# A prompt-attention tile with two key blocks, handled branch by branch instead of with both branches in a bank

## Chip, core and metric

The kernel runs on one core of a Trainium2 chip. The metric is device time in microseconds (us) of one execution; a profile is one execution recorded by the hardware profiler. The core's engines work side by side, each through its own list of instructions in order, and wait for one another by semaphores: TensorE (PE, with its weight loads shown apart as PEld), VectorE (DVE), ScalarE (ACT), GpSimd (POOL), and SyncE (SP), which issues nearly all DMAs. Matrix products land in PSUM, which has 8 banks of 128 x 512 fp32 values. Only PE writes products there; DVE and ACT copy them out; POOL works in SBUF.

## What is computed

A two-layer decode step with 512 prompt tokens and 8 samples of 4 new tokens. Layer 0 mixes tokens by a gated MLP in chunks; layer 1 is attention with three branches (compressed keys, selected blocks, window); each layer has a SwiGLU feed-forward part. The part that matters here is the attention of the prompt rows, with 16 heads of 64 over 4 key-value heads. Cut to its core:

```
def masked_softmax(s, mask):
    s = jnp.where(mask, s, -jnp.inf)
    m = jnp.max(s, axis=-1, keepdims=True)
    m = jnp.where(jnp.isfinite(m), m, 0.0)
    e = jnp.where(mask, jnp.exp(s - m), 0.0)
    return e / jnp.maximum(jnp.sum(e, axis=-1, keepdims=True), 1e-30)

def nsa_mixer(xn, pos, w_in, q_norm, w_out, branches):
    ...
    o_cmp, o_slc, o_win = branches(q_n, rope(q_n, pos))
    o = (gates[..., 0:1] * o_cmp.astype(jnp.float32) + gates[..., 1:2] * o_slc.astype(jnp.float32)
         + gates[..., 2:3] * o_win.astype(jnp.float32))
    return o.astype(xn.dtype).reshape(B, T, N_HEADS * HEAD_DIM) @ w_out
```

With 512 prompt keys in 8 blocks and the top 16 taken, the selected branch sees every causal key, and so does the window of 512. Both branches are therefore dense causal attention, over their own keys and values.

## The kernel before, in words

The prompt's queries form 4 tiles of 128 rows. The tile at index qt sees qt + 1 key blocks of 128. A **unit** u is one query tile with two heads (one in each half of the partitions, called g2 = 0 and 1); there are PAIRS = 32 units. They run from the largest tile down: units 0 to 7 have four key blocks, 8 to 15 three, 16 to 23 two, 24 to 31 one. Each unit has two branches br (selected 0, window 1); v = 2u + br numbers unit and branch together, so there are 64 v.

For each v the steps are:

- *scores* (PE): one product per head; the second operand already carries the sign, so that a minimum serves as the maximum.
- *mask and minimum* (DVE): the causal mask is added on the diagonal block, then a reduction over the keys gives the row's minimum.
- *exponentials* (ACT), with the row's sum as a by-product, written to the SBUF buffer PB.
- *reciprocal* of the sums (DVE), and *scaling* of the exponentials by it and by the gate (POOL, line 2762).
- *turning* (PE, line 1231): 128 x 128 transposes of the scaled values into banks 5 to 7, which are used in rotation; turning number n waits until number n - 3 has been copied out.
- *copies* of the turned values to PTs in SBUF, by ACT and DVE.
- *weighing* (PE, lines 1246 and 1251): products with the values, both branches and the compressed branch summed in bank 4, then a copy by ACT to oT (*heads*, line 1864).

There are two forms of this, and WIDE is the unit at which one gives way to the other.

**Branch by branch** (u < WIDE). `scores(v)` (line 1203) fills banks 2br and 2br + 1, one head in each, and waits until the exponentials of the same branch of the unit before have read them. DVE runs `maxima(v)` (2581, 2582) for each branch, ACT runs `exps(v)` (1847) for each branch, two activations of (qt + 1) x 128 columns each. Each (v, g2) is turned into a bank of its own, so a unit has four turnings on three banks. ACT copies head half g2 = 0 (1878), DVE half 1 (2594). The turning follows one unit behind the scores, the weighing two.

**Both branches in a bank** (u >= WIDE). `narrow_scores(u)` (1214) puts both branches of a head into one bank, at columns 0 and 256, and uses two banks for one unit and two for the next. DVE has one mask and one minimum for the unit (2602, 2603); ACT has four exponentials (1857). The turnings of both heads of a branch share a bank, and ACT (1870) and DVE (2616) each copy one whole bank of 512; in the last tile a unit fills one bank, copied by DVE alone. The turning follows two units behind the scores, the weighing three.

The order on each engine is written out by loops over u. PE's loop body is: scores, weighing, turning. ACT's is: exponentials of branch 0, heads, copy of branch 0, exponentials of branch 1, copy of branch 1, in the first form; and heads, copy, four exponentials in the second. DVE's is: reciprocal of the unit before, mask and minimum for each branch, copy, reciprocal, copy, in the first form.

Of the kernel before, what the change touches and what calls it, by code (L numbers as in the profile page):

```python
# [150 lines left out]
def build_program(nc, x_prompt, x_sample, cache_kv_cmp, cache_kv_slc, state_kv_win, page_table,  # L151
# [263 lines left out]
    PAIRS = QT * NH // 2  # L415
# [6 lines left out]
    def head(p, g2, r):  # L422
        return (2 * p + g2) * R + r

    WIDE = PAIRS // 2
    LAST_TILE = 3 * PAIRS // 4
    WSTEPS = 2 * WIDE

    def weighed_in(u):

        return u - 2 if 2 <= u < WIDE + 2 else u - 3 if WIDE + 3 <= u < PAIRS + 3 else None

    def turned_in(u):

        return u - 1 if 1 <= u <= WIDE else u - 2 if WIDE + 2 <= u < PAIRS + 2 else None

    def turn_number(v, g2):

        u, br = v // 2, v % 2
        if u < WIDE:  # L440
            return 2 * v + g2
        return 2 * WSTEPS + (2 * (u - WIDE) + br if u < LAST_TILE else 2 * (LAST_TILE - WIDE) + u - LAST_TILE)

    TURNS_SPLIT = 2 * WSTEPS + 2 * (LAST_TILE - WIDE)

# [2349 lines left out]
```

## Time and profile before

| | us |
|---|---|
| median of 3 runs | 1559.05 |
| lowest and highest | 1557.52, 1560.67 |
| the profiled execution | 1554.97 |
| its span in the trace | 1553.1 |
| PE busy in the span | 1515.4 (98%) |
| DVE, ACT, POOL busy | 1052.7, 643.1, 94.5 |

The profiler's records cover the span; the execution's own time has a little more around it. Times in the views are microseconds from the start of the span. Matmuls overlap in PE's pipeline, so that two rows in a row may overlap by some hundredths; the chain of waits counts each piece from where it takes over. A row of the timeline ends in square brackets if its engine stood idle before it, with the idle time and the engine and line that ended it. The prompt attention described above lies between about 928 and 1075 us; its unit 16 begins at 1018.55.

### The profile page before, as it was taken

What the parts mean: (1) busy time and instruction counts of PE and PEld (TensorE: products, weight loads), DVE (VectorE), ACT (ScalarE), POOL (GpSimd) and SP (SyncE); (2) the same over time, 40 slices, a digit from 0 to 9 for tenths busy, and PEclk for the clock granted to TensorE, in tenths of its full rate; (3) what the DMA queues carried; (4) which work ended last, traced back from release to release, by engine and by line L of the source; (5) the groups of instructions that cost most, each with busy time, mean ns of one, the idle gap of its engine ahead of it and who ended that gap; (6) DMA issues with size and microseconds to landing.
All of it is one profiled execution on the core that took longest, in us unless ns stands there. A gap on an engine that the chain in (4) does not pass through costs nothing.

```text
span 1553.1 us, 31096 instructions
## 1 busy us (share of the span) xinstructions
PE 1515.4 (98%) x12766; PEld 1435.1 (92%) x12766; DVE 1052.7 (68%) x1566; ACT 643.1 (41%) x1107; POOL 94.5 (6%) x155
## 2 busy tenths in 40 slices
PE   7999999999999999999999898999899999999998
PEld 7999999999999999999999766776699999999998
DVE  5337754358977869757256787877667969678952
ACT  6335321233333324335343667777553324333421
POOL 0000000000000000000000124554000000000000
PEclk9999999999999999999999999999999999999999
DMA  5248322332132323232224604104542222323231
GB/s 171 82 151 269 109 63 81 99 97 93 55 109 68 123 82 109 69 121 83 88 81 149 177 20 150 56 1 137 137 110 86 91 87 86 113 69 122 77 104 69
DMA packets 135819, 157.14 MB, mean 101 GB/s; under 512 B 11802, under 2 KB 119634, under 8 KB 135282
## 3 DMA queue, kind: packets, MB, share of 16 engines
q1 hardware_dynamic: 135618, 155.42, 31.7%
q8 instruction: 86, 1.41, 0.4%
q14 instruction: 35, 0.29, 0.1%
q10 hardware_dynamic: 80, 0.02, 0.0%
HBM read 149.58 MB, written 14.16 MB: 105 GB/s over the span
## 4 chain that ended last, share of the span: by engine, by line
PE 88%; DVE 7%; ACT 3%; issue 1%; DMA 0%; POOL 0%; DVEq 0%; SPq 0%; ACTq 0%
PE PS L718 40%; PE PS L957 21%; PE PS L748 10%; PE PS L1231 2%; PE PS L1246 2%; PE PS L1148 2%; PE PS L1203 1%; PE PS L755 1%; DVE wl L1972 1%; PE PS L1111 1%; PE PS L912 1%; PE PS L1214 1%; PE PS L1266 1%; PE PS L1366 0%; PE PS L1309 0%
## 5 line engine op out<-in xcount | busy, mean ns | idle before, releaser
L1477 ACT ACTIVATE wh<-raw 128x2048 fp32r<-128x2048 f32 (+2 forms) x90 | 143.5, 1594 | 227.2 <-PE PS L718 140.2
L1972 DVE TENSOR_TENSOR wl<-raw,wh 128x2048 fp32r<-128x2048 f32 (+2 forms) x90 | 170.1, 1890 | 53.7 <-ACT wh L1477 53.6
L2026 DVE TENSOR_TENSOR hT<-PS,hT 128x544 f32<-128x544 f32 (+1 forms) x104 | 75.1, 722 | 135.0 <-PE PS L718 134.4
L957 PE MATMUL PS<-opL,whA 128*128 128x272 f32 x512 | 148.5, 290 | 0.0
L957 PE MATMUL PS<-opH,whA 128*128 128x272 f32 x512 | 147.7, 288 | 0.3 <-DVE wlB L2279 0.3
L957 PE MATMUL PS<-opH,wlA 128*128 128x272 f32 x512 | 147.7, 288 | 0.0
L718 PE MATMUL PS<-act0h,wh 128*128 128x272 f32 x640 | 133.3, 289 | 0.4 <-DVE sg L2171 0.4
L718 PE MATMUL PS<-act0l,wh 128*128 128x272 f32 x640 | 132.2, 288 | 0.0
L718 PE MATMUL PS<-act0h,wl 128*128 128x272 f32 x640 | 132.1, 288 | 0.0
L748 PE MATMUL PS<-wh,act0h 128*128 128x256 f32 x448 | 128.4, 287 | 0.0
L748 PE MATMUL PS<-wh,act0l 128*128 128x256 f32 x448 | 126.3, 282 | 0.0
L748 PE MATMUL PS<-wl,act0h 128*128 128x256 f32 x448 | 126.3, 282 | 0.0
L957 PE MATMUL PS<-opL,whB 128*128 128x272 f32 x384 | 111.4, 290 | 0.0
L957 PE MATMUL PS<-opH,wlB 128*128 128x272 f32 x384 | 110.7, 288 | 0.0
L957 PE MATMUL PS<-opH,whB 128*128 128x272 f32 x384 | 110.6, 288 | 0.0
L718 PEld LDWEIGHTS PS<-act0h,wh 128*128 128x128 f32 x640 | 100.0, 188 | 0.7 <-issue 0.5
L718 PEld LDWEIGHTS PS<-act0l,wh 128*128 128x128 f32 x640 | 100.0, 188 | 0.0
L718 PEld LDWEIGHTS PS<-act0h,wl 128*128 128x128 f32 x640 | 99.9, 188 | 0.0
L957 PEld LDWEIGHTS PS<-opH,whA 128*128 128x128 f32 x512 | 96.5, 189 | 0.8 <-DVE wlB L2279 0.8
L957 PEld LDWEIGHTS PS<-opH,wlA 128*128 128x128 f32 x512 | 96.4, 188 | 0.0
L957 PEld LDWEIGHTS PS<-opL,whA 128*128 128x128 f32 x512 | 96.1, 188 | 0.0
L718 PE MATMUL PS<-f1h,wl 128*128 128x272 f32 x448 | 92.7, 288 | 0.0
(400 smaller groups left out, 3876.7 us busy)
## 6 DMA issues: line engine op xcount, KB each, us to landing
raw<-in_ffn_w_gate SPq DMA_DIRECT2D x44, 512.0 KB
raw<-in_ffn_w_up SPq DMA_DIRECT2D x44, 512.0 KB
raw<-in_a_w_in SPq DMA_DIRECT2D x32, 512.0 KB
raw<-in_ffn_w_down SPq DMA_DIRECT2D x64, 256.0 KB
raw<-in_a_w_out SPq DMA_DIRECT2D x16, 512.0 KB
crows<-in_cache_kv_cmp SPq DMA_DIRECT2D x32, 256.0 KB, 2.9
cache<-in_state_kv_win SPq DMA_DIRECT2D x8, 1024.0 KB, 7.3
out_kv_win_sample<-in_state_kv_win SPq DMA_DIRECT2D x8, 1016.0 KB
```

Of the source, the lines that this page charges most:

```text
L718: mm = pe.matmul(PS[:, 4 * ps + 2 * mt + h, 0:HALF], W[:, rs, k, mt * P:mt * P + P], Xp[:, k * T + h * HALF:k * T + h * HALF + HALF], star ...
L748: mm = pe.matmul(PS[:, 4 * ps + t // 2, t % 2 * CW:t % 2 * CW + CW], Xp[:, a:a + P], W[:, rs, k, :], start=(k == 0 and W is wh and Xp is x ...
L755: mm = pe.matmul(PS[c:c + 32, 4 * r + 2, 0:CW], few[:, k, :], raw[:, r, k, :], start=(k < 4), stop=(k >= 4))
L912: pe.matmul(PS[:, 4 + 2 * mt, ch * P:ch * P + P], vt[:, ch, f0:f0 + P], wsT[:, g, :], start=False, stop=(ch == QT - 1))
L957: mm = pe.matmul(PS[:, bank, 0:HALF], w, X[:, x, k, :], start=(k == 0 and not last and X is opH), stop=(k == 3 and last))
L1111: tr = pe.transpose(PS[:, 2 * (m % 2) + p, pg * P:pg * P + P], rows, ident)
L1148: mm = pe.matmul(PS[:, 4 + y % 2, 0:n], W2[:, y % 2, l, :], x[:, :, l, :], start=(l == 0), stop=(l == 7))
L1231: tr = pe.transpose(PS[:, 5 + n % 3, c0 + kt * P:c0 + kt * P + P], probs_at(v, g2)[:, kt * P:kt * P + P], ident)
L1246: mm = pe.matmul(PS[64 * g2:64 * g2 + 64, 4, 0:P], kvtok[:, kt, c0:c0 + HD], turned_at(v, g2)[:, kt * P:kt * P + P], start=(br == 0 and kt ...
L1477: act.activation(wh[:, rs, 0:kn, :], raw[:, rs, 0:kn, :], ACT.Copy).then_inc(w_hi, 1)
L1972: dve.tensor_tensor(wl[:, rs, 0:kn, :], raw[:, rs, 0:kn, :], wh[:, rs, 0:kn, :].bitcast(F32), ALU.subtract).then_inc(w_ready, 1)
L2026: dve.tensor_tensor(h, psum_u(s, mt), h, ALU.add).then_inc(free[s], 1)
```

## The change

One number is changed, the unit at which the first form gives way to the second. It was 16, the first unit with two key blocks, and becomes 24, the first unit with one.

```
-    WIDE = PAIRS // 2
+    WIDE = 3 * PAIRS // 4
     LAST_TILE = 3 * PAIRS // 4
     WSTEPS = 2 * WIDE
```

So units 16 to 23 go through `scores`, `maxima`, `exps` and `probs_turned` instead of the narrow versions. `weighed_in` and `turned_in`, which say in which turn of the loop a unit is weighed and turned, follow, and so do the numbers that semaphore waits are made of.

On PE, in the units with two key blocks, before. The names are: PS is PSUM, KTb the keys, qTr the queries, PTs the copied turned values, kvtok the values, cst the identity, PB the exponentials.

```order
L1214 MATMUL PS<-KTb,qTr 128x256 [waits exponentials]
L1214 MATMUL PS<-KTb,qTr 128x256 x3
L1246 MATMUL PS<-PTs_153,kvtok 64x128 [waits heads_stored,probsT_act]
L1246 MATMUL PS<-PTs_153,kvtok 64x128 x3
L1246 MATMUL PS<-PTs_153,kvtok 64x128 [waits probsT_dve]
L1246 MATMUL PS<-PTs_153,kvtok 64x128 x3
L1251 MATMUL PS<-kvtok,vcz 64x128 x2
L1231 MATMUL PS<-cst,PB 128x128 [waits probsT_dve,probs_scaled]
```

And the same place on PE now, from the scores on through the turning:

```order
L1203 MATMUL PS<-KTb,qTr 128x256 [waits exponentials]
L1203 MATMUL PS<-KTb,qTr 128x256
L1203 MATMUL PS<-KTb,qTr 128x256 [waits exponentials]
L1203 MATMUL PS<-KTb,qTr 128x256
L1246 MATMUL PS<-PTs_152,kvtok 64x128 [waits heads_stored,probsT_dve,probsT_act]
L1246 MATMUL PS<-PTs_152,kvtok 64x128 x3
L1246 MATMUL PS<-PTs_153,kvtok 64x128 [waits probsT_dve,probsT_act]
L1246 MATMUL PS<-PTs_153,kvtok 64x128 x3
L1251 MATMUL PS<-kvtok,vcz 64x128 x2
L1231 MATMUL PS<-cst,PB 128x128 [waits probsT_dve,probs_scaled]
L1231 MATMUL PS<-cst,PB 128x128
L1231 MATMUL PS<-cst,PB 128x128 [waits probsT_act]
```

The scores now wait once for each branch, the values weighed come from two buffers instead of one, and the turned halves go to one bank each.

On ACT, in the units with two key blocks, before:

```order
L1857 ACTIVATE PB,hstn<-PS,hstn 128x256 [waits probs_transposed,row_maxima]
L1857 ACTIVATE PB,hstn<-PS,hstn 128x256 x3
L1864 ACTIVATE oT<-PS 128x128 [waits heads_out]
L1870 ACTIVATE PTs_151<-PS 128x512 [waits heads_out,probs_transposed]
L1857 ACTIVATE PB,hstn<-PS,hstn 128x256 [waits probs_transposed,row_maxima]
```

and now:

```order
L1847 ACTIVATE PB,hst<-PS,hst 128x256 [waits probs_transposed,row_maxima]
L1847 ACTIVATE PB,hst<-PS,hst 128x256
L1864 ACTIVATE oT<-PS 128x128 [waits heads_out]
L1878 ACTIVATE PTs_152<-PS 128x256 [waits heads_out,probs_transposed]
L1847 ACTIVATE PB,hst<-PS,hst 128x256 [waits probs_transposed,row_maxima]
L1847 ACTIVATE PB,hst<-PS,hst 128x256
L1878 ACTIVATE PTs_153<-PS 128x256 [waits heads_out,probs_transposed]
```

The four exponentials of a unit are parted in two pairs, with the heads and a copy between them; the one copy of 512 became two of 256. On DVE a mask of 4 x 128, a minimum, a reciprocal and a copy of 512 a unit became two masks of 2 x 128, two minima, two reciprocals and two copies of 256. SP's list is the same.

## Rows read from the trace of the kernel before

**Rows 1.** The page: the chain that ended last, shares by engine.
```profile
PE 88%; DVE 7%; ACT 3%; issue 1%; DMA 0%; POOL 0%; DVEq 0%; SPq 0%; ACTq 0%
```

**Rows 2.** Busy time by stretch: PE, PEld, DVE, ACT, POOL; granted clock, DMA.
```profile
1018.50:1045.00 26.50, 23.91 (x254) 18.35 (x252) 19.23 (x29) 18.42 (x69) 14.38 (x26) 1.00 0.01 1
...
1072.00:1100.00 28.00, 23.07 (x359) 17.33 (x361) 18.29 (x47) 15.59 (x41) 0.00 (x0) 1.00 0.57 188
```

**Rows 3.** Chain in order of time, three key blocks: start, us, what.
```profile
1013.84 1.49 PE PS L1203 x8
1015.33 1.46 PE PS L1246 x24
...
1017.01 1.60 PE PS L1231 x12
```

**Rows 4.** Timeline of one unit with three key blocks: start, us, engine, instruction.
```profile
1013.14 0.57 ACT L1847 ACTIVATE PB<-PS,hst 128x384 f32<-128x384 f32 x1
...
1014.41 0.30 PEld L1203 LDWEIGHTS PS<-KTb,qTr 64*128 64x128 f32 x4 [0.34 <-ACT PB L1847]
1014.74 0.43 DVE L2581 TENSOR_TENSOR PS<-PS,late 128x256 f32<-128x256 f32 x1 [0.17 <-PE PS L1203]
1015.20 0.96 DVE L2582 TENSOR_REDUCE hst<-PS 128x2 f32<-128x768 f32 x1
...
1016.20 0.58 ACT L1847 ACTIVATE PB<-PS,hst 128x384 f32<-128x384 f32 x1 [1.45 <-DVE hst L2582]
...
1017.32 0.27 ACT L1864 ACTIVATE oT<-PS 128x128 f32<-128x128 f32 x1
1017.53 0.49 ACT L1878 ACTIVATE PTs<-PS 128x384 f32<-128x384 f32 x1
...
1018.07 0.31 PEld L1231 LDWEIGHTS PS<-cst,PB 128*128 128x128 f32 x3 [0.16 <-ACT PTs L1878]
```

**Rows 5.** Timeline of ACT and DVE, then PE's chain, two key blocks.
```profile
1033.69 0.60 ACT L1870 ACTIVATE PTs<-PS 128x512 f32<-128x512 f32 x1 [0.30 <-PE PS L1231]
1034.18 0.47 ACT L1857 ACTIVATE PB<-PS,hstn 128x256 f32<-128x256 f32 x1
...
1034.63 0.47 ACT L1857 ACTIVATE PB<-PS,hstn 128x256 f32<-128x256 f32 x1
...
1048.84 0.69 DVE L2603 TENSOR_REDUCE hstn<-PS 128x4 f32<-128x512 f32 x1
...
1037.42 1.06 PE PS L1214 x8
1038.48 1.02 PE PS L1246 x16
1039.51 0.22 PE PS L1251 x4
1039.72 1.02 PE PS L1231 x8
```

**Rows 6.** Timeline of PE around the switch at unit 16.
```profile
1018.55 1.13 PE L1214 MATMUL PS<-KTb,qTr 64*128 64x256 f32 x8
...
1024.09 0.55 PE L1231 MATMUL PS<-cst,PB 128*128 128x128 f32 x3 [1.59 <-ACT PTs L1878]
1024.57 1.14 PE L1214 MATMUL PS<-KTb,qTr 64*128 64x256 f32 x8
...
1029.03 0.66 PE L1231 MATMUL PS<-cst,PB 128*128 128x128 f32 x4 [0.59 <-POOL PB L2762]
1030.10 0.66 PE L1231 MATMUL PS<-cst,PB 128*128 128x128 f32 x4 [0.41 <-POOL PB L2762]
```

**Rows 7.** Chain of the last tile's scores; timeline of POOL with two and one key blocks.
```profile
1047.41 0.65 PE PS L1214 x8
...
1034.01 2.16 POOL L2762 TENSOR_SCALAR PB<-PB,hstn,gates 128x256 f32<-128x256 f32 x4 [1.22 <-DVE hstn L2609]
...
1052.62 1.73 POOL L2762 TENSOR_SCALAR PB<-PB,hstn,gates 128x128 f32<-128x128 f32 x4 [0.72 <-DVE hstn L2609]
```

## The prediction, made before the changed kernel was run

> **What bounds the kernel now.** I read the page first. The chain that ended last is 88% TensorE (PE), 7% VectorE (DVE) and 3% ScalarE (ACT), with 0% for DMA [rows 1]. So a change counts only if it makes PE wait, or spares it a wait. Then the chain in the stage that the change touches. In the tile with three key blocks its PE pieces touch one another: 1.49 us for the scores of a unit, 1.46 and 0.22 (1016.79 to 1017.01) for weighing, 1.60 for turning, 4.77 us in all from 1013.84, and the next unit's scores follow at once [rows 3]. PE is the bound there. In the stretch that holds the tile with two key blocks, 1018.5 to 1045 us, PE is busy for 23.91 of 26.50 us [rows 2]. The missing 2.6 us are three waits: 1.59 us for an ACT copy, then 0.59 and 0.41 for GpSimd (POOL) [rows 6]. All three belong to the switch from the branch-by-branch form to the form with both branches in a bank. After it the tile runs without a gap: scores 1.06, weighing 1.02 + 0.22, turning 1.02, 3.32 us a unit, PE alone [rows 5].
>
> **What does not change.** PE executes the same products over the same shapes, in other groups: the eight units of this tile stay worth 3.32 us of PE each. SP's list is the same, and its waits stand at the same events: the load for sample 4 at the weighing of unit 23, that for sample 5 at the last scores. So only PE's waits enter the sum: those inside the units with two key blocks, and those of the switch, which moves from unit 16 to unit 24.
>
> **Part 1: eight units branch by branch.** The question is whether the other engines keep up when PE needs only 3.32 us a unit. With three key blocks one round can be followed in the trace, from a unit's first scores at 1013.84 on the chain [rows 3]: mask at 1014.74, minimum at 1015.20, first exponentials at 1016.20, heads copied at 1017.32, ACT's copy of the first turned half at 1017.53, and at 1018.07 the weights load of the last quarter of turning, which waits for that copy because it takes over its bank [rows 4] (three banks serve four turnings a unit). That is 4.23 us; the quarter itself takes 0.40 (a fourth of 1.60), so 4.63 us for the round, under PE's 4.77. PE wins by 0.14 us.
>
> The same round with two key blocks:
> - scores of one branch, half of 1.06 [rows 5]: 0.53; and until the mask starts 0.155, as above (1014.74 - 1013.84 - half of 1.49): 0.685.
> - mask, unchanged, 1015.20 - 1014.74: 0.46.
> - minimum over 512 values: that reduction took 0.69 [rows 5], plus 0.04 to ACT (1016.20 - 1015.20 - 0.96 [rows 4]): 0.73.
> - two exponentials of 256, each 0.45 (1034.18 to 1034.63) [rows 5]: 0.90.
> - heads copied, 1017.53 - 1017.32: 0.21.
> - ACT's copy of 256: the 512-wide one took 0.60 [rows 5], the 384-wide one 0.49 [rows 4], so 0.38, plus 0.05 until PE's load (1018.07 - 1017.53 - 0.49): 0.43.
> - PE starts again, 0.03 (an estimate), does its two transposes, a fourth of 1.02, and loses about 0.08 by starting from a standstill (three transposes after the wait of 1.59 held PE for 0.48 until the scores at 1024.57, against 0.40 in the stream) [rows 6]: 0.37.
>
> The sum is 0.685 + 0.46 + 0.73 + 0.90 + 0.21 + 0.43 + 0.37 = 3.79 us. PE's work is 3.32. The round takes over as the bound and PE waits 0.47 us a unit. In the form it replaces, the turning runs two units behind the scores, and the round has a unit more of time.
>
> Unit 16 still weighs and turns for three key blocks (1.06 + 1.68 + 1.60 = 4.34 us of PE) and hides the round. Unit 17 still weighs for three (1.06 + 1.68 + 1.02 = 3.76) and loses 0.03. Units 18 to 23 lose 0.47 each, 2.82. **Part 1: +2.85 us.** Bounds: with each of three handovers 0.05 us shorter the round is 3.64 and the part +1.9; with each 0.05 longer it is 3.94 and the part +3.9.
>
> **Part 2: the switch moves.** At unit 16 it cost 6.02 us from scores to scores (1018.55 to 1024.57 [rows 6]) against 4.34 of work: 1.68, since ACT had four exponentials queued ahead of the copy that PE needed. At unit 24: scores of the last tile 0.65 [rows 7], weighing 1.24, 0.05 to ACT, heads 0.21, four exponentials of 128 at 0.34 each (0.56 with 384, 0.45 with 256, so 0.11 less again) 1.36, the copy 0.43, PE 0.37: 4.31 us against 2.91 of work, 1.40, which is 0.28 less. The two POOL waits after it: before, the first turning of unit 16's probabilities stood 4.46 us behind the scores of unit 17 (1024.57 to 1029.03). With one key block this path is shorter by 0.41 (scores), 0.54 (a minimum over 512 instead of 1024, at 0.27 for 256 by 0.96 and 0.69) and 0.22 (two POOL scalings of 0.43 instead of 0.54 [rows 7]): 3.29. But PE reaches the point after 0.65 + 1.24 + 0.65 = 2.54 already, and waits 0.75, then about 0.46 for the second branch (0.86 of POOL less 0.40 of turning): 1.21 against 1.00 now, 0.21 more. **Part 2: -0.28 + 0.21 = -0.07 us;** a restart more or less at each wait makes it -0.4 to +0.3.
>
> From unit 27 on both kernels run the same rows in the same order, and what follows (the samples' attention, then the feed-forward layer) waits for no DMA on the chain; it only shifts.
>
> **Total: +2.8 us.** The profiled execution took 1554.97 us with a span of 1553.1 and would become 1557.8. The median shown, 1559.05, is 4.1 us above that execution; with the same shift it is 1561.8.
>
> **A rule that speaks against the change.** The granted clock was 1.00, the 2.4 GHz level, in the stretch with the three waits and also from 1072 to 1100 us, where PE was busy for only 23.07 of 28.00 us [rows 2]. The Trainium skill (TensorE: Matmul & The Clock Gate, section "A second HAM failure mode: psum-queue depth-cycling") tells of a kernel whose TensorE paused briefly and often while it cycled through PSUM banks, and whose clock swung between its levels. Here PE would still be busy for 88% of each unit, more than the 82% of the stretch at full clock, so the trace speaks against it; it is rival D.
>
> **The rivals.**
> A, the forecast: the round through ACT's copy sets 3.65 to 3.95 us a unit, +1.7 to +3.9 us. Chance 0.65.
> B, PE keeps the bound, as it does by 0.14 us with three key blocks. Then part 1 is nothing and part 2 stands: -0.4 to +0.3 us, 1559.0. It needs the round to be 0.47 us shorter than its rows say. Chance 0.12. A gain beyond 0.2% would need PE's waits of the switch, 2.6 us, to vanish and more besides; 0.04 stand for that and for luck in the measurement.
> C, slower beyond 0.2%, by a second stop in each unit. The second branch's scores wait for its last exponentials to free their bank. With three key blocks these started at 1013.14 and PE's load came at 1014.41 [rows 4], 1.27 later; with 256 that is 1.27 - 2 x 0.11 = 1.05. In the round above they start 0.685 + 0.46 + 0.73 + 0.90 + 0.21 + 0.28 = 3.27 after the unit's first scores and free the bank at 4.32, and PE wants it at 3.79 + 0.53 = 4.32. It stands on the edge. Any further delay stops PE a second time, and DVE's next mask, queued behind the reciprocal that waits for the same exponentials, comes later too. At 4.05 us a unit: 6 x 0.73, +4.4 us, 1563.4. It decides from 3.86 us a unit. Chance 0.15.
> D, the clock falls to its 1.2 GHz level in this tile: at most PE's 8 x 3.32 doubled, +26.6 us, 1585.7. Chance 0.02.
> E, the shift meets something later that I have not seen, in either direction: 0.02.
> That the change does not do what it says can be left out: the instructions' order shows the eight units moved.
>
> **How the numbers follow.** A change of 0.2%, 3.1 us, is about what a measurement of this kernel can tell from none. Of A's 0.65, 0.20 lies above it, by the size of the round and by the spread of the runs (1557.52 to 1560.67). Slower: 0.20 + 0.15 + 0.02 + 0.01 = 0.38. Faster: 0.04. Within 0.2%: 0.58. The range for 8 in 10 goes from B, 1558.8 with a little noise, to C with some, 1565.0; D and the outer ends stay out.
>
> **What would show it.** Right: in the changed profile the scores of units 18 to 23 stand 3.7 to 3.9 us apart; in each unit PE's last quarter of turning waits for ACT's copy (line 1878); the wait of 1.59 us at unit 16 is gone and one of about 1.3 stands at unit 24, followed by two for POOL. Wrong: units 3.33 us apart (B), a wait for the exponentials of line 1847 before the second branch's scores (C), a clock below 1.00 (D), or a difference that arises outside 1018 to 1075 us.

## The result, and the profile after

The changed kernel took 1561.47 us (median of 22 runs, 1558.49 to 1564.42), the kernel before 1558.14 us (22 runs, 1555.88 to 1561.67). The ratio is 1.0023 (95%: 1.0017 to 1.0029), which is +3.6 us (2.6 to 4.5); the medians differ by 3.3. The forecast was 2.8 us more than the kernel before.

The profiled execution of the changed kernel took 1560.65 us with a span of 1558.9. The page's shares are nearly those of before; compare [rows 1].

```profile
PE 87%; DVE 7%; ACT 3%; issue 1%; DMA 0%; POOL 0%; DVEq 0%; SPq 0%; ACTq 0%
```

A difference of 5.8 us between two spans of 1550 doesn't show there. It shows in stretches. The span from one unit's first scores to the next one's I call the **pitch**. In us:

| | before | after |
|---|---|---|
| start of unit 16 | 1018.55 | 1019.17 |
| unit 16, unit 17 | 6.02, 2.74 | 4.57, 4.03 |
| unit 18 | 3.38 | 3.82 |
| units 19 to 23, each | 3.33 | 3.82 or 3.83 |
| units 24, 25, 26 | 2.91, 2.91, 2.48 | 4.43, 1.88, 2.65 |
| **units 16 to 26 in all** | **37.09** | **40.52** |
| unit 27 to the samples' scores | 19.5 | 19.5 |
| the samples' attention, to line 1366 | 43.1 | 44.8 |
| from there to the end | 434.9 | 434.9 |

So the span's 5.8 us are 0.6 from a later start of this tile, 3.43 in the units that the change touches, and 1.75 in the samples' attention, where the code is the same. The rest shifts. The 0.6 is chance from one execution to the next: in a second profile of the kernel before, unit 16 began at 1020.45 and not at 1018.55.

In the eight units, the chain in order of time (start, us, what) is no longer PE alone as in [rows 5]. One round of it, from PE's stop in one unit to the stop in the next:

```profile
1035.06 0.44 PE PS L1231 x2
1035.49 0.66 PE PS L1203 x4
...
1036.17 0.44 DVE PS L2581
...
1036.64 0.70 DVE hst L2582
...
1037.37 0.62 ACT PB L1847 x3
1037.98 0.20 issue
1038.19 0.15 ACT PB L1847
1038.34 0.09 issue
1038.44 0.40 ACT PTs L1878
...
1038.88 0.44 PE PS L1231 x2
```

That is the round of the prediction, piece by piece: scores of one branch, mask, minimum, two exponentials, the heads (they hide in the 0.09 after 1038.34 and in the pieces beside it), ACT's copy, PE's last two transposes. It takes 3.82 us. The timeline of the same unit (start, us, engine, instruction, in brackets the idle time ahead of it and what ended it) shows what else is close:

```profile
1035.95 0.17 DVE L2586 RECIPROCAL hst<-hst 128x2 f32<-128x2 f32 x1
1035.97 0.30 PEld L1203 LDWEIGHTS PS<-KTb,qTr 64*128 64x128 f32 x4 [0.25 <-ACT PB L1847]
1036.17 0.43 DVE L2581 TENSOR_TENSOR PS<-PS,late 128x256 f32<-128x256 f32 x1
...
1037.85 0.88 PE L1231 MATMUL PS<-cst,PB 128*128 128x128 f32 x6
...
1038.44 0.39 ACT L1878 ACTIVATE PTs<-PS 128x256 f32<-128x256 f32 x1
...
1038.88 0.44 PE L1231 MATMUL PS<-cst,PB 128*128 128x128 f32 x2 [0.16 <-ACT PTs L1878]
```

PE stands for 0.16 us ahead of its last two transposes; the weights load for the second branch's scores waits 0.25 us for the last exponentials (scores then take 1.17 to 1.18 instead of 1.06); and DVE goes from the reciprocal into the mask within 0.05 us, so that the path through the reciprocal is nearly as long. With the stretched turning this makes 0.51 us a unit.

The switch, PE's timeline of the waits from unit 24 on (the scores of 24 begin at 1050.73), to be held against [rows 6]:

```profile
1054.79 0.44 PE L1231 MATMUL PS<-cst,PB 128*128 128x128 f32 x2 [1.29 <-ACT PTs L1878]
...
1058.46 0.44 PE L1231 MATMUL PS<-cst,PB 128*128 128x128 f32 x2 [0.70 <-POOL PB L2762]
1059.32 0.44 PE L1231 MATMUL PS<-cst,PB 128*128 128x128 f32 x2 [0.42 <-POOL PB L2762]
```

1.29, 0.70 and 0.42 instead of 1.59, 0.59 and 0.41. Busy time by stretch (columns as in [rows 2]) in units 18 to 23, and in the samples' attention:

```profile
1027.70:1050.70 23.00, 22.01 (x218) 15.07 (x216) 19.40 (x48) 15.93 (x69) 13.13 (x25) 1.00 0.01 1
...
1079.20:1124.00 44.80, 36.27 (x656) 27.50 (x655) 27.87 (x76) 25.32 (x73) 0.00 (x0) 1.00 0.53 144
```

The granted clock is 1.00, the 2.4 GHz level, in both. PE counts as busy for 22.01 of 23.00 us though its products are worth 3.32 of each 3.83: a product whose weights come late is recorded as a longer one. Busy time would have shown a third of the loss.

### The profile page after: what moved, and what is told of

The parts are those of the page before. It is cut to its first block, busy times and chain, and to the rows that moved or that the text cites. A ratio compares the mean times of both kernels' runs of the same rounds, so it can differ in the third digit from the quotient of the medians.

```text
span 1558.9 us, 31168 instructions
## 1 busy us (share of the span) xinstructions
PE 1517.8 (97%) x12766; PEld 1433.9 (92%) x12766; DVE 1056.7 (68%) x1598; ACT 643.7 (41%) x1115; POOL 95.0 (6%) x155
## 3 DMA queue, kind: packets, MB, share of 16 engines
q8 instruction: 86, 1.41, 0.4%
## 4 chain that ended last, share of the span: by engine, by line
PE 87%; DVE 7%; ACT 3%; issue 1%; DMA 0%; POOL 0%; DVEq 0%; SPq 0%; ACTq 0%
PE PS L718 40%; PE PS L957 21%; PE PS L748 10%; PE PS L1231 2%; PE PS L1246 2%; PE PS L1148 2%; PE PS L1203 2%; PE PS L755 1%; DVE wl L1972 1%; PE PS L1111 1%; PE PS L912 1%; PE PS L1266 1%; ACT PB L1847 1%; PE PS L1343 0%; PE PS L1366 0%
```

## The experiments

Theory A: the round through the first branch's exponentials and ACT's copy sets the pitch. Rival C, which I also call the third round: the second branch's scores stop PE as well, and that sets it. Rival R, formed on the trace after: the second branch's reciprocal, ahead of the mask in DVE's list, sets it.

**Both kernels again**, for the spread from run to run, beside the others.

> The changed kernel once more, unaltered. It gives the pitch of units 18 to 23 (3.83 us in the first profile) a second reading, and asks whether TensorE's 1.52 us stop inside the samples' weighing (line 1343, no releaser in the trace) belongs to the kernel or to that execution. If it belongs to the kernel, it stands at the same instruction again and the time is about 5 us above before; if to the execution, it is gone or elsewhere, the samples' part takes 43.1 us as in the kernel before, and the time is 3.4 us above before, the difference of the prompt attention alone.

> The kernel before once more, for a second look at the samples' part. TensorE's stop without a releaser inside line 1343 came in four of five profiles of kernels with the switch at unit 24 (1.52, 0.42, 0.69, 0.90 us, and none), always after 60 of 64 products of the second group, and not in the one profile of the kernel before. If it belongs to the stream of the kernels with the switch at 24, it is absent here, and the samples' part from line 1309 to line 1366 takes 43.1 us again; if it comes and goes in any kernel, it may show here too, by about 0.7 us.

Measured: the changed kernel 1562.85 us against 1557.58, ratio 1.0034 (1.0022 to 1.0047), pitches as above to 0.01 us, 40.48 from unit 16 to 27. The kernel before 1557.19 us, pitches as above to 0.01, 37.09. So the +3.4 us of this stretch belong to the change and recur; the samples' part took 43.8 and 43.1 us, and its loss does not recur in size. The 5.3 us between the medians of these few runs are more than the 3.6 of the 22 runs; the two intervals overlap.

**ACT's copy ahead of the heads**, units 16 to 23:

```
+            swap = t is not None and w is not None and 16 <= u < WIDE
+            if swap:
+                probs_turned(2 * t)
             if w is not None:
                 heads_out(w)
...
-            if t is not None and t < WIDE:
+            if t is not None and t < WIDE and not swap:
                 probs_turned(2 * t)
```

> In units 16 to 23 ScalarE's copy of the first turned half stands ahead of the copy of the heads instead of behind it. That shortens the round that my prediction rests on (scores, mask, minimum, exponentials, heads, copy, last quarter of turning) by the heads' 0.16 us. If that round alone sets the pace, the pitch of units 18 to 23 falls from 3.83 to about 3.67 us. The rival: a second round of the same length (last exponentials, reciprocal, mask, minimum, first exponentials, heads and copy, last exponentials) holds the pace by itself; both copies still stand in it, so the pitch stays at 3.82, and only TensorE's wait moves from the last quarter of turning elsewhere.

Measured: 1559.8 us in its profiled execution, pitch 3.86 to 3.87, no gain and a loss of 0.04. PE's wait for ACT's copy has gone to 0.04 (the first "issue" below), but the chain shows the scores in two pieces of 0.63 and 0.70, and the timeline why:

```profile
1038.53 0.04 issue
...
1039.01 0.63 PE PS L1203 x4
...
1039.65 0.70 PE PS L1203 x4
```

```profile
1037.65 1.35 PE L1231 MATMUL PS<-cst,PB 128*128 128x128 f32 x8
...
1038.13 0.38 ACT L1878 ACTIVATE PTs<-PS 128x256 f32<-128x256 f32 x1
1038.41 0.27 ACT L1864 ACTIVATE oT<-PS 128x128 f32<-128x128 f32 x1
1038.57 0.48 ACT L1847 ACTIVATE PB<-PS,hst 128x256 f32<-128x256 f32 x1
...
1039.64 0.30 PEld L1203 LDWEIGHTS PS<-KTb,qTr 64*128 64x128 f32 x4 [0.41 <-ACT PB L1847]
```

A third round has taken over, and it is rival C's: the second branch's scores wait for the last exponentials; those stand in ACT's list behind the copy, the copy behind PE's first turned half, and that behind the second branch's scores of the same turn (0.70 + 1.02 + 0.22, then some 0.4 of turning to 1038.13, 0.44 of ACT, 1.07 of exponentials: 3.86).

That round did not stand at 3.86 in the changed kernel; this edit made it so. The copy can start 0.48 us after PE begins to turn (1037.65 to 1038.13). In the changed kernel it started 0.59 after (1037.85 to 1038.44), because the heads were ahead of it: the third round had 0.11 us to spare there and was about 3.71 long, by these rows. The edit takes the heads' 0.16 out of round A, but puts them between the copy and the second branch's exponentials, which is in the third round: 3.71 + 0.16 = 3.87. So the run doesn't say what round A alone would have given.

**The reciprocal behind the next mask and minimum**, units 16 to 23:

```
-            if 1 <= u <= WIDE:
+            late_sums = 16 <= u < WIDE
+            if 1 <= u <= WIDE and not late_sums:
                 inverse_sums(2 * u - 1)
             if u < WIDE:
                 maxima(2 * u)
+                if late_sums:
+                    inverse_sums(2 * u - 1)
```

> In units 16 to 23 VectorE does the reciprocal of the second branch behind the next unit's first mask and minimum instead of ahead of them. That opens the second round (by way of the reciprocal) and leaves the first as it is. If the first round alone or both set the pace: pitch 3.82 us, unchanged. If only the second did, the pitch falls to about 3.7.

Measured: 1563.99 us in its profiled execution, pitch 3.82 to 3.83, unchanged. POOL gets its sums later, and PE now waits for it:

```profile
1039.73 0.43 DVE L2581 TENSOR_TENSOR PS<-PS,late 128x256 f32<-128x256 f32 x1 [0.22 <-PE PS L1203]
...
1042.20 0.67 PE L1231 MATMUL PS<-cst,PB 128*128 128x128 f32 x4 [0.15 <-POOL PB L2765]
```

One wait of 0.16 gave place to one of 0.15. The pitch alone therefore decides nothing: the edit made a round of its own (minimum, reciprocal, POOL, the last half of the turning, scores, mask), which takes 3.82 us too, and the chain of this kernel runs through it. What decides is the mask. With the reciprocal out of its way it waits for PE's scores (0.22) and starts 0.75 us after the unit's first scores (1038.98 to 1039.73), as in the changed kernel (1035.42 to 1036.17). So the reciprocal had not held it there: R was close behind A, but A set the pitch.

**Both edits together.**

> Both edits together: the first round is 0.16 us shorter, the second is open. If the two rounds tie at 3.82, as I read the trace, this is the first kernel whose pitch falls: to about 3.66 us (0.68 scores, 0.47 mask, 0.73 minimum, 0.91 exponentials, 0.44 copy, 0.43 last quarter). If the first round alone counted, it equals the kernel with the copy first. The time should be about 1 us under the changed kernel's, less than can be measured well, so the pitch is what counts.

Measured: 1562.26 us, ratio 1.0035 (1.0021 to 1.0049), pitch 3.86 to 3.87. A miss: the third round, with the heads put into it, stands as with the first edit alone, and the reciprocal is no part of it.

**The heads behind all exponentials and copies**, units 16 to 23. This takes the heads out of rounds A and R and does not put them into the third:

```
-            if w is not None:
+            late = w is not None and 16 <= u < WIDE
+            if w is not None and not late:
                 heads_out(w)
...
                 probs_turned(2 * t + 1)
+            if late:
+                heads_out(w)
```

> Switch at unit 24; in units 16 to 23 ScalarE copies the heads behind the second branch's exponentials and copy, out of all rounds. The kernels with one round shortened showed no gain, since three rounds of nearly one length stand side by side: by ScalarE's first copy to the last quarter of turning, by the reciprocal to the next mask (both 3.82 us), and by the second branch's scores through weighing and turning to ScalarE's copy (3.82 to 3.86). The heads' 0.16 us lie in the first two, and in the third only if ScalarE's copy waits for them. Expected: pitch of units 18 to 23 3.66 to 3.75 us. If one round alone set the pace and I named the wrong ones, it stays at 3.82.

Measured: 1564.28 us in its profiled execution; pitch 3.70 in the eight units, 0.12 to 0.13 less. The chain there:

```profile
1038.62 1.18 PE PS L1203 x8
1039.79 1.02 PE PS L1246 x16
1040.82 0.22 PE PS L1251 x4
1041.03 0.81 PE PS L1231 x6
1041.84 0.04 issue
1041.88 0.44 PE PS L1231 x2
```

and from the timeline:

```profile
1040.96 1.35 PE L1231 MATMUL PS<-cst,PB 128*128 128x128 f32 x8
...
1041.44 0.38 ACT L1878 ACTIVATE PTs<-PS 128x256 f32<-128x256 f32 x1
```

The copy now starts 0.48 us after PE begins to turn, as early as it did with the copy first, and 3.70 is the length that the third round had in the changed kernel (3.71 by the rows above), while A and R would have come to 3.82 - 0.16 = 3.66 (an estimate from the same rows). On the chain only PE's own pieces and 0.04 of waiting are left, but they are worth 3.71 and not 3.32: the scores take 0.12 more and the turning 0.27, since its weights loads wait for other engines in each unit. The gain was given back at the switch, where PE now waited 0.36 us for the heads (line 1864) and then 1.23 for the copy: unit 24 took 4.79 instead of 4.43. Units 16 to 27 took 40.10, 0.4 less than the changed kernel.

**A small ACT instruction more**, ahead of the heads in units 9 to 14 and 18 to 23: it only lengthens the rounds that pass through ACT's heads, with three key blocks and with two.

```
             act.wait_ge(a_o, 2 * u + 2)
+            if 7 <= u < 13 or 16 <= u < 22:
+                act.activation(small[:, ...one column], cst[:, 0:1], ACT.Copy)
             act.activation(oT[...], PS[:, 4, 0:P], ACT.Copy).then_inc(a_oh, 1)
```

> Switch at unit 24, plus one ScalarE instruction of one column (about 0.2 us, its own time is read from the profile) just ahead of the heads' copy, in units 9 to 14 (three key blocks) and 18 to 23 (two). Nothing else changes. If the rounds bind with two key blocks and have 0.14 us to spare with three, the pitch rises by nearly the whole 0.2 us with two (3.82 to about 4.0) and by only about 0.06 with three (4.78 to about 4.84). The rival, TensorE as the bound in both tiles: no change in either.

Measured: 1564.76 us in its profiled execution. ACT's timeline shows what the instruction adds, by the starts of the row of it and the next:

```profile
1038.04 0.20 ACT L1866 ACTIVATE small<-cst 128x1 f32<-128x1 f32 x1
1038.13 0.27 ACT L1867 ACTIVATE oT<-PS 128x128 f32<-128x128 f32 x1
```

0.09 us. With two key blocks the pitch went from 3.82 to 3.91 to 3.92: all of the 0.09 is paid, as on a path that is the bound. With three it went from 4.78 to 4.83, and the chain shows the turning at 1.66 instead of the 1.60 of [rows 3]:

```profile
1007.57 1.66 PE PS L1231 x12
...
1012.40 1.66 PE PS L1231 x12
```

So with three key blocks 0.05 of the 0.09 is paid: the round stood about 0.04 us under the bound, not the 0.14 that I had worked out.

**The switch at unit 20**, four units of each form:

```
-    WIDE = 3 * PAIRS // 4
+    WIDE = 5 * PAIRS // 8
```

> The switch at unit 20, half way: units 16 to 19 branch by branch, 20 to 23 with both branches in a bank. If each unit with two key blocks in the first form costs 0.5 us beyond the first two, units 18 and 19 stand 3.82 apart, the switch costs about 1.5 us and the two POOL waits as in the kernel before, and units 22 on stand 3.33 apart; the prompt attention takes about 1.3 to 1.5 us more than before, against 3.4 with the switch at 24. If the loss came from the switch's place and not from the units, it would be near 0 or near 3.4.

Measured: 1560.97 us, ratio 1.0025 (1.0014 to 1.0036); from unit 16 to 24 32.05 us against 28.79 before and 31.56 after, +3.26 where +1.3 to +1.5 was expected. To unit 27 the three took 40.35, 37.09 and 40.52, so that by the time alone this is the outcome I had written down for the rival, "near 3.4". The pitches speak against it: units 16 to 19 took 4.57, 4.02, 3.82 and 3.83, as expected, and lost about 1.5. The rest was lost at the switch, which I had mis-sized. PE's timeline:

```profile
1042.18 0.44 PE L1231 MATMUL PS<-cst,PB 128*128 128x128 f32 x2 [2.25 <-ACT PTs L1878]
1042.55 1.55 PE L1214 MATMUL PS<-KTb,qTr 64*128 64x256 f32 x8
1044.03 1.98 PE L1246 MATMUL PS<-PTs,kvtok 128*64 128x128 f32 x16
```

It waits 2.25 us for the copy instead of 1.59. The four exponentials ahead of that copy are those of unit 16 before, but PE has only 3.32 us of work to put beside them instead of 4.34. The scores and the weighing after it are stretched by 0.4 and 0.9 us, and the busy time by stretch (columns as in [rows 2]) shows why:

```profile
1042.60:1044.00 1.40, 1.40 (x9) 0.73 (x8) 0.43 (x1) 0.00 (x0) 0.00 (x0) 0.69 0.00 0
1044.00:1046.40 2.40, 2.40 (x24) 2.04 (x22) 2.01 (x3) 0.00 (x0) 0.12 (x1) 0.50 0.00 0
```

The granted clock is 1.00 before and through the wait, and falls to 0.50, the 1.2 GHz level, just after it. Unit 21 took 3.81 us for 2.30 of work (scores 1.06, weighing 1.24): 1.51 us went while the clock was down. The first POOL wait is hidden by that, and the second is 0.34 instead of 0.41. The clock fell in one other kernel between 880 and 1550 us, the one with the ACT instruction more, behind its stop of 3.16 us (see below): 0.50 from 1111 to 1113. In the changed kernel and the kernel before it stayed at 1.00 through these units, with waits of up to 1.29 and 1.59. So the price of a switch depends on the PE work of the unit in which it falls, and here also on the clock. The clock was seen in one profiled execution; the ratio of all eight, +3.9 us (2.2 to 5.6), agrees with it in size.

**The kernel before, with the switch mended.** If 1.7 us are lost at the switch because four exponentials stand ahead of a copy, the copy can go first in that one unit, and the reciprocal of unit 16 ahead of the mask of unit 17:

```
+            if u == WIDE:
+                probs_turned(2 * t)
             if WIDE <= u < PAIRS:
                 narrow_exps(u)
-            if t is not None and t < WIDE:
+            if t is not None and t < WIDE and u < WIDE:
                 probs_turned(2 * t)
...
+            if u == WIDE + 1:
+                narrow_sums(u - 1)
-            elif u < PAIRS:
+            if WIDE <= u < PAIRS:
                 narrow_maxima(u)
-            if WIDE < u <= PAIRS:
+            if WIDE + 1 < u <= PAIRS:
                 narrow_sums(u - 1)
```

> The kernel before (switch at unit 16) with its three waits taken away where they arise: at unit 16 ScalarE makes the first copy of the turned values ahead of the four exponentials instead of behind them, and at unit 17 VectorE does the reciprocal of unit 16 ahead of the mask and minimum of unit 17. Neither leaves anything out. If the loss of both kernels is what the engines' order at the switch and in the rounds makes it, the wait of 1.59 us vanishes and so do the POOL waits of 0.59 and 0.41; units 16 to 23 take 28.79 - 2.6 = 26.2 us and the kernel is 2.6 us faster than before, ratio 0.9983. The rival: what is late next (the exponentials start 0.4 us later) puts part of the wait back, a gain of 1 to 2 us.

Measured: 1555.79 us (11 runs) against 1557.63 (15), ratio 0.9990 (0.9981 to 0.9999), 1.6 us less (0.2 to 3.0). Units 16 to 27 took 34.84 us against 37.09: 2.25 less, where 2.6 was expected and 1 to 2 by the rival; part of the wait did come back, as the rival says. PE's three waits have gone; in their place stand slower turning and one new wait, for the exponentials:

```profile
1019.59 1.13 PE L1214 MATMUL PS<-KTb,qTr 64*128 64x256 f32 x8
...
1023.93 1.14 PE L1214 MATMUL PS<-KTb,qTr 64*128 64x256 f32 x8
...
1029.30 1.14 PE L1214 MATMUL PS<-KTb,qTr 64*128 64x256 f32 x8 [0.46 <-ACT PB L1857]
```

Unit 16 takes its 4.34 us of work and no more. This is the fastest kernel of the study, by a margin that its interval just holds.

## The stop in the samples' attention

The 1.75 us in the samples' part come from a single stop of PE, between two products of one line, with no semaphore to end it. PE's timeline in the changed kernel:

```profile
1103.25 1.92 PE L1343 MATMUL PS<-cache,PTd 128*32 128x128 f32 x60
...
1106.69 0.41 PE L1343 MATMUL PS<-cache,PTd 128*32 128x128 f32 x4 [1.52 <-issue]
```

It stands after the 60th of 64 products in six of the fourteen profiles, for 0.42 to 3.16 us, and in none of the other eight. All six are among the eight profiles of kernels with the switch at unit 24; none of the six profiles with the switch at 16 or 20 has it. In what follows, waits on a semaphore that has long been reached were put ahead of the samples' first scores; they do nothing but take places in PE's list, of which the change itself had added 8. The 16 waits below became 8 instructions (the trace counts 31104 in place of 31096), and 32 became 16. This is the edit on the kernel before (twice), and with 32 for the 16 on the changed kernel:

```
         pe.wait_ge(a_oh, PAIRS)
+        for _ in range(16):
+            pe.wait_ge(a_oh, PAIRS)
         d_scores(0)
```

> The kernel before with 8 more semaphore instructions on TensorE ahead of the samples' part, all of them waits that are long met; no other change. From there on TensorE's list stands at the same instruction count as in the kernels with the switch at 24, which have 8 semaphore instructions more in the prompt attention. Six of seven profiles of those show a stop of 0.42 to 3.16 us after 60 of the 64 products of line 1343's second group; three of three with a shorter list show none. If the stop hangs on the place in the instruction list, it appears here at the same product; if it hangs on what the prompt attention leaves behind (timing of the loads), it stays away.

> The same as the other kernel with 8 more semaphore instructions, for a second look, since one of seven profiles did not show the stop. By the instruction list's place: the stop at product 60 in at least one of the two; by timing: in neither.

> The changed kernel with 16 more semaphore instructions on TensorE ahead of the samples' part. If the stop hangs on the place in the instruction list, it moves to an earlier product, 16 instructions being 8 pairs of load and product: after 52 of 64 instead of 60. If it hangs on timing or on that product itself, it stays at 60.

Measured: 1555.14 and 1557.43 us for the kernel before with 8 places more, 1560.4 us for the changed kernel with 16 more, in one profiled execution each; the stop is in none of the three, and the samples' part took 43.1 us in each. So the place in the list alone does not bring the stop: with 8 more the kernel before has the list of the changed one there. The packets tell more. The page counts 86 packets of 16 KB on the queue "q8 instruction". Looking for the one nearest to this group of products, as the DMA view of a fifth of a microsecond (1104.10 to 1104.30 in the changed kernel, 1105.90 to 1106.10 in the kernel with the ACT instruction more, 1095.30 to 1095.50 in the kernel before with 8 places more) gives, by queue, packets, MB and share:

```profile
q8 instruction: 1, 0.02, 28.9%
q1 hardware_dynamic: 10, 0.01, 19.2%
```

```profile
q8 instruction: 1, 0.02, 34.2%
q1 hardware_dynamic: 2, 0.00, 5.2%
```

```profile
q1 hardware_dynamic: 43, 0.08, 100.1%
q8 instruction: 1, 0.02, 29.3%
```

The packet in all fourteen profiles, in us from the group's first product (minus is ahead of it), each by the start of the 0.1 us in which it began; the next packet after it, from 1.6 us on, brought no stop to this group:

| kernel | packet | stop | PE goes on |
|---|---|---|---|
| after, again | 0.1 | 0.42 | 2.34 |
| copy first | 0.2 | 0.69 | 2.62 |
| reciprocal late | 0.4 | 0.90 | 2.82 |
| after | 0.9 | 1.52 | 3.44 |
| heads late | 1.2 | 1.74 | 3.66 |
| ACT instruction more | 2.4 | 3.16 | 5.08 |
| before, before again, mended switch | -3.3, -3.3, -3.4 | none | |
| switch at 20, both edits | -3.4, -3.8 | none | |
| before with 8 more (two) | -4.0, -3.8 | none | |
| after with 16 more | -9.8 | none | |

In all six with a stop the packet came after the group had begun, and PE went on 2.2 to 2.7 us after it; in all eight others it came at least 3.2 us ahead. The last row goes with a list of PE shifted by 16 places; it is one profile, and that the packet follows PE's list is my reading of it. I read q8 as the queue that brings PE's instructions, and the stop as PE having run out of them. No run tests this reading by itself: that the packet is late in each of the six, and in none of the others, is what the traces show. Why it is late is open: data transfers filled the DMA engines up to about 1104 in the changed kernel, but the same load passed an early packet in the kernel before with 8 more (100.1% beside it), and the latest packet came when the data had nearly drained (5.2%). How often the stop falls in unprofiled executions can't be seen. The touched units' 3.43 us lie within the 2.6 to 4.5 of the ratio. The two profiles of the changed kernel itself lost 1.75 and 0.66 us in the samples' part; with their mean of 1.2 in every execution the sum would be 4.6, just outside, so the stop is probably rarer or shorter in them.

The Trainium skill (Runtime: NRT & Kernel Launch, section "Instruction fetch mechanics") says that instructions come in 16 KiB blocks through a DMA queue of the sequencer's own and that crossing a block costs little, "mostly hidden". The packets' size agrees (1.41 MB in 86); the stops of up to 3.16 us do not, if they are such crossings, as I read them.

## The prediction, step by step

- **What bounds the kernel.** Right. All of the touched stretch's +3.43 us is PE waiting or going slower; its work there is the same, about 34.0 us by its pieces, of 37.09 before and of 40.52 after.
- **The round (part 1).** The mechanism was right, and most of the pieces were: minimum 0.69 and two exponentials 0.46 apart, as the rows had said. Two were off and partly cancel: the heads hold the copy back by 0.16 and not 0.21, and PE's last two transposes take 0.44 and not 0.37. The pitch was 3.82 to 3.83 where 3.79 stood in the sum. Units 18 to 23 lost 3.04 us (22.96 less 6 x 3.32), predicted 2.82.
- **Units 16 and 17.** The step that failed in size: "unit 16 hides the round", unit 17 loses 0.03. They lost 0.23 and 0.27. I had looked at the copy alone. In unit 16 the weights load of the second branch's scores already waits for exponentials (0.35 us), and its scores take 1.28 instead of 1.06; that needs no round to be full. In unit 17 the scores run in 1.07, but the turning waits 0.04 for ACT's copy and takes 0.81 + 0.44 around it, 0.27 more than in the stream. That copy is not late by the round: it starts 0.48 after PE begins to turn (1026.48 to 1026.96), as in the experiments where nothing else held ACT back. With two key blocks the last quarter of the turning waits for the copy of the first in any case, and this short path was no term of my sum.
- **Part 1 in all**: 3.54, predicted 2.85, inside the bounds of 1.9 to 3.9.
- **The switch (part 2).** The wait at unit 24 was 1.29, "about 1.3" predicted; the stall of the unit 1.52 against 1.40 predicted and 1.68 before: -0.16, not -0.28. The POOL waits came to 0.70 and 0.42, 0.12 more and not 0.21 more. Part 2 in all -0.04, predicted -0.07, near it by luck: two errors of about 0.1 cancel. The rest of the 3.43 is some 0.07 of small gaps in the kernel before.
- **Rival B** (PE keeps the bound): fell. I gave PE a margin of 0.14 us with three key blocks; the small ACT instruction showed about 0.04. The sum of pieces cannot tell so small a margin.
- **Rival C** (a second stop): it was near the edge, about 0.11 us under the pitch by the rows and not level with it. The second branch's scores cost 0.11 to 0.12 of each 3.83 by waiting for exponentials, and once the copy was put first, which lengthened this round, it became the bound, at 3.86, the value from which I had it decide.
- **Rival D** (clock): fell, 1.00 through the tile. The rule of the Trainium skill (TensorE: Matmul & The Clock Gate, section "A second HAM failure mode: psum-queue depth-cycling") shows no effect here, with PE stopped for 0.16 us in each of six units. With the switch at unit 20 the clock did fall, after one long wait at the switch and not behind the tile's short ones, which were all that I had weighed.
- **Rival E** (something later): it is there, a late packet of instructions as I read it, +1.75 us in the profiled execution of the changed kernel. Its chance of 0.02 was too small for what six of fourteen profiles show. "It only shifts" was wrong for the samples' part.
- **The number.** Measured 1561.47, predicted 1561.8, with the kernel before at 1558.14 in the runs beside it instead of the 1559.05 I started from. So the step up was 3.3 to 3.6, not 2.8, and the median came within 0.3 of the forecast partly by luck: the start was 0.9 too high and the step 0.5 to 0.8 too low. The touched units account for 3.43. The terms that were too small are those of units 16 and 17 (0.50 where 0.03 stood) and of units 18 to 23 (3.04 where 2.82 stood).

## What to carry to other kernels

When PE's work in a unit shrinks, follow every round that goes through the other engines and back, and list those within two tenths of a microsecond of each other. Here two stood at 3.82 or just under, and a third at 3.71. When an instruction is moved out of one round, look which round it is moved into: the copy put first took 0.16 out of the first two and put it into the third (3.86), the reciprocal put late made a new round of 3.82, and only the heads put last left the third as it was (3.70). A switch between two forms costs what the first unit's engine lists put ahead of the item that PE needs; look there first, since two items moved at the switch were worth 2.25 us in the trace. And where PE has stood for long, look at the granted clock behind it before you look for another wait. Measure a margin by adding a known small delay to the path, not by summing rows.

## What the runs showed that I had not expected

- PE stopped for 0.42 to 3.16 us between two products of one line when a 16 KB instruction packet came 0.1 to 2.5 us after the group's start, and went on 2.2 to 2.7 us after the packet.
- The granted clock fell from 1.00 to 0.50 behind a PE wait of 2.25 us in one kernel and a PE stop of 3.16 us in another; the first cost 1.51 us of stretched products in the next unit.
- A one-column ACT activation is recorded as 0.20 us and delays what is behind it by 0.09.
- A turning whose weights loads wait 0.04 us for another engine takes 0.81 + 0.44 us for eight transposes, against 1.02 in the stream.
